# Gates by tanh of half the argument, with a quarter of the row factor applied at the output

**Trace summary.** The page is one execution under the profiler, slowest core; times in us unless marked ns, Lnnn a source line. Parts: engine busy times, 40 slices in busy tenths (PEclk is TensorE's granted clock), DMA queues, the critical chain, the costliest instruction groups (busy, mean ns, idle before and its releaser), DMA issues.

```text
span 570.4 us, 8017 instructions; the slowest of 8 cores (566.7 to 570.4 us)
## 1 busy us (share of the span) xinstructions
PE 553.0 (97%) x3089; PEld 493.6 (87%) x3089; DVE 426.9 (75%) x508; ACT 375.6 (66%) x493; POOL 37.5 (7%) x25
## 2 busy tenths in 40 slices
PE   7999999999999999999989999999999999989994
PEld 7888889999988899899889988998889889968884
DVE  3888566876868978877776785668686767689994
ACT  4865535676677767767765777458646667657784
POOL 0646400000000000000000000000000000000021
PEclk8999999999999999999999999999999999989998
DMA  7996554668566665875565598689788987999972
GB/s 215 319 325 215 172 166 167 209 230 257 185 230 199 208 218 193 255 261 194 188 197 185 188 290 261 219 269 271 227 287 256 281 255 252 295 349 277 338 277 75
DMA packets 38790, 134.83 MB, mean 236 GB/s; under 512 B 4576, under 2 KB 5216, under 8 KB 38624
## 3 DMA queue, kind: packets, MB, share of 16 engines
q1 hardware_dynamic: 37024, 128.54, 70.0%
q10 hardware_dynamic: 1728, 5.78, 3.2%
HBM read 133.25 MB, written 1.05 MB: 235 GB/s over the span
## 4 chain that ended last, share of the span: by engine, by line
PE 88%; ACT 4%; DVE 3%; issue 2%; DMA 1%; ACTq 0%; DVEq 0%
PE ps L885 28%; PE ps L808 18%; PE ps L810 17%; PE ps L809 17%; ACT w_hi L673 2%; PE ps L976 2%; PE ps L997 2%; DMA gain_sb<-gain_in 1%; PE ps L1022 1%; DVE w_lo L678 1%; ACT probs L1230 1%; PE ps L949 1%; PE ps L990 1%; DVE w_lo_late L678 0%; PE ps L962 0%
## 5 line engine op out<-in xcount | busy, mean ns | idle before, releaser
L678 DVE TENSOR_TENSOR w_lo<-raw,w_hi 128x1024 fp32r<-128x1024 f32 (+1 forms) x213 | 263.6, 1261 | 67.2 <-ACT w_hi L673 63.0
L673 ACT ACTIVATE w_hi<-raw 128x1024 fp32r<-128x1024 f32 (+1 forms) x213 | 220.5, 1054 | 97.7 <-PE ps L810 50.3
L808 PE MATMUL ps<-w_hi,x_hi 128*128 128x512 f32 (+1 forms) x341 | 134.9, 396 | 5.3 <-DVE w_lo L665 2.9
L809 PE MATMUL ps<-w_lo,x_hi 128*128 128x512 f32 (+1 forms) x341 | 132.6, 389 | 0.0
L810 PE MATMUL ps<-w_hi,x_lo 128*128 128x512 f32 (+1 forms) x341 | 132.5, 389 | 0.0
L885 PE MATMUL ps<-x_hi,w_hi 128*128 128x320 f32 x384 | 88.2, 311 | 0.0
L885 PE MATMUL ps<-x_hi,w_lo 128*128 128x320 f32 x384 | 87.5, 309 | 0.0
L885 PE MATMUL ps<-x_lo,w_hi 128*128 128x320 f32 x384 | 87.4, 309 | 0.0
L808 PEld LDWEIGHTS ps<-w_hi,x_hi 128*128 128x128 f32 x341 | 64.7, 190 | 19.0 <-DVE x_lo L1572 3.1
L810 PEld LDWEIGHTS ps<-w_hi,x_lo 128*128 128x128 f32 x341 | 64.6, 189 | 13.4
L809 PEld LDWEIGHTS ps<-w_lo,x_hi 128*128 128x128 f32 x341 | 64.8, 190 | 11.1
(11 more groups left out here) (154 smaller groups left out, 648.5 us busy)
## 6 DMA issues: line engine op xcount, KB each, us to landing
raw<-weights_in SPq DMA_DIRECT2D x212, 512.0 KB, 6.1
raw_late<-weights_in SPq DMA_DIRECT2D x15, 512.0 KB, 9.7
x_land<-x_t_in SPq DMA_DIRECT2D x15, 320.0 KB, 13.5
bias_a<-place_a_in ACTq DMA_DIRECT2D x7, 640.0 KB, 6.7
residual<-x_own_in SPq DMA_DIRECT2D x1, 1024.0 KB, 9.7
bias_a<-place_a_in SPq DMA_DIRECT2D x1, 640.0 KB, 9.0
bias_b<-place_b_in SPq DMA_DIRECT2D x1, 512.0 KB, 9.7
bias_b<-place_b_in ACTq DMA_DIRECT2D x1, 512.0 KB, 7.9
```

Of the source, the lines that this page charges most:

```text
L673: nc.scalar.activation(w_hi[:, g % SPLIT, part], raw_piece(g)[:, part], ACT.Copy).then_inc(hi_ready, 1)
L678: nc.vector.tensor_tensor(lo_piece(g)[:, part], raw_piece(g)[:, part], w_hi[:, g % SPLIT, part].bitcast(F32), ALU.subtract).then_inc(lo_re ...
L808: nc.tensor.matmul(out_ap, s_hi, m_hi, start=first, stop=False, skip_group_check=shared)
L809: nc.tensor.matmul(out_ap, s_hi, m_lo, start=False, stop=False, skip_group_check=shared)
```

**Starting point.**

- time, median of 3 runs: 571.95 us (570.85 to 572.79)
- time of the profiled execution: 572.2 us
- its span on the slowest core: 570.4 us (all cores 566.7 to 570.4)
- TensorE busy: 553.0 us, 97%
- VectorE busy: 426.9 us, 75%
- ScalarE busy: 375.6 us, 66%
- TensorE idle from 290 to 302 us: 12.00 - 10.56 = 1.44 us
- TensorE idle from 500 to 510 us: 10.00 - 7.64 = 2.36 us
- granted clock, mean over the span: 0.990 (all cores 0.990 to 0.996)

**Reference program.**

```python
def reference(x, norm_gain, w_in, rel_bias_a, t5_bias, sinks_b, w_branch_a, w_branch_b, w_out, final_gain):
        h = rmsnorm(x, norm_gain)
        proj = h @ w_in
        q_a, k_a, v_a, z_a, q_b, k_b, v_b, z_b, g_a, g_b = jnp.split(
            proj, list(np.cumsum(IN_WIDTHS)[:-1]), axis=-1)
        att_a = chunked_relbias_attention(
        ...
        u_a = (jax.nn.silu(z_a) * att_a) @ w_branch_a
        att_b = sliding_window_sink_gqa(
        ...
        u_b = (jax.nn.silu(z_b) * att_b) @ w_branch_b
        mixed = jax.nn.sigmoid(g_a) * u_a + jax.nn.sigmoid(g_b) * u_b
        x = x + mixed @ w_out
    return rmsnorm(x, final_gain)
```

**Patch.** The identity is sigmoid(a) = (1 + tanh(a / 2)) / 2. The gates compute tanh of r/2 times the projection, and VectorE adds 1 in the same instruction that multiplies. The halves and, for z, the factor r are left out there: z is twice what it was without r, and the mix is four times what it was without r. Both are made up for by r/4 where the output leaves PSUM.

```diff
+        rms_half = small[:, 3:4]
+        rms_quarter = small[:, 4:5]
...
-                        nc.scalar.activation(tok[:, :], G, ACT.Sigmoid, scale=rms_own).then_inc(z_sig_ready, 1)
+                        nc.scalar.activation(tok[:, :], G, ACT.Tanh, scale=rms_half).then_inc(z_tanh_ready, 1)
...
-                        nc.scalar.activation(sig[:, mixer, r], G, ACT.Sigmoid, scale=rms_own).then_inc(group_taken, 1)
+                        nc.scalar.activation(gate[:, mixer, r], G, ACT.Tanh, scale=rms_half).then_inc(group_taken, 1)
...
+                        nc.vector.tensor_scalar(rms_half, rms_own, 0.5, None, ALU.mult)
+                        nc.vector.tensor_scalar(rms_quarter, rms_own, 0.25, None, ALU.mult)
...
-                    nc.vector.scalar_tensor_tensor(tok[:, :], G, rms_own, tok[:, :], ALU.mult, ALU.mult).then_inc(group_taken, 1)
+                    nc.vector.scalar_tensor_tensor(tok[:, :], tok[:, :], 1.0, G, ALU.add, ALU.mult).then_inc(group_taken, 1)
...
-                    nc.vector.tensor_tensor(sig[:, B, r], O, sig[:, B, r], ALU.mult).then_inc(block_taken, 1)
+                    nc.vector.scalar_tensor_tensor(gate[:, B, r], gate[:, B, r], 1.0, O, ALU.add, ALU.mult)\
+                        .then_inc(block_taken, 1)
...
-                    nc.vector.tensor_tensor(tok[:, :], O, sig[:, A, r], ALU.mult).then_inc(block_taken, 1)
+                    nc.vector.scalar_tensor_tensor(tok[:, :], gate[:, A, r], 1.0, O, ALU.add, ALU.mult).then_inc(block_taken, 1)
...
-                    nc.vector.tensor_tensor(sig[:, A, r], ps[:, U_BANKS[r]], sig[:, A, r], ALU.mult).then_inc(u_taken, 1)
+                    nc.vector.scalar_tensor_tensor(gate[:, A, r], gate[:, A, r], 1.0, ps[:, U_BANKS[r]], ALU.add, ALU.mult)\
+                        .then_inc(u_taken, 1)
...
-                    nc.vector.tensor_tensor(y_flat[:, OUT_COLS[r]], ps[:, Y_BANKS[r], :out_width(r)],
-                                            residual_flat[:, OUT_COLS[r]], ALU.add).then_inc(y_added, 1)
+                    nc.vector.scalar_tensor_tensor(y_flat[:, OUT_COLS[r]], ps[:, Y_BANKS[r], :out_width(r)], rms_quarter,
+                                                   residual_flat[:, OUT_COLS[r]], ALU.mult, ALU.add).then_inc(y_added, 1)
```

More of the change, by code:

```diff
@@ L444, in build @@
         w_hi = sb("w_hi", [P, SPLIT, COLS], F32R)
-        sig_at = place[0]
-        sig = sb("sig", [P, 2, OUT_BLOCKS, HALF])
+        gate_at = place[0]
+        gate = sb("gate", [P, 2, OUT_BLOCKS, HALF])
         v_two = sb("v_two", [P, SPAN, 2, 2, HEAD_DIM], F32R)
-        sig_end = place[0]
+        gate_end = place[0]
         land_at = place[0]
@@ L483, in build @@
         part_b = sb("part_b", [P, HALF // 2], where=[p_at + 4 * 4 * HALF])
-        here = [sig_at]
+        here = [gate_at]
         v_first_two = sb("v_first_two", [P, SPAN, 2 * EARLY_PAIRS, 2, HEAD_DIM], F32R, where=here)
-        assert here[0] <= sig_end
-        here = [sig_at]
+        assert here[0] <= gate_end
+        here = [gate_at]
         square = sb("square", [P, 2, CTX], where=here)
@@ L583, in build @@
         group_taken = sem("group_taken")
-        z_sig_ready = sem("z_sig_ready")
+        z_tanh_ready = sem("z_tanh_ready")
         kv_taken = sem("kv_taken")
@@ L1037, in run @@
                     for u in range(HALF // P):
-                        mm = nc.tensor.transpose(T[:, u * P:(u + 1) * P], sig[:, A, r, u * P:(u + 1) * P], ident[:, :])
+                        mm = nc.tensor.transpose(T[:, u * P:(u + 1) * P], gate[:, A, r, u * P:(u + 1) * P], ident[:, :])
                     mm.then_inc(turned, 1)
@@ L1394, in run @@
                     n = s[1]
-                    dve.wait_ge(z_sig_ready, [g for g, w in enumerate(GROUPS) if w[0] == "z"].index(n) + 1)
-                    nc.vector.scalar_tensor_tensor(tok[:, :], G, rms_own, tok[:, :], ALU.mult, ALU.mult).then_inc(group_taken, 1)
+                    dve.wait_ge(z_tanh_ready, [g for g, w in enumerate(GROUPS) if w[0] == "z"].index(n) + 1)
+                    nc.vector.scalar_tensor_tensor(tok[:, :], tok[:, :], 1.0, G, ALU.add, ALU.mult).then_inc(group_taken, 1)
                 elif name == "own_turn":
@@ L1524, in run @@
                     dve.wait_ge(group_taken, GROUPS.index(("gate", A, r)) + 1)
-                    nc.vector.tensor_tensor(tok[:, :], O, sig[:, A, r], ALU.mult).then_inc(block_taken, 1)
+                    nc.vector.scalar_tensor_tensor(tok[:, :], gate[:, A, r], 1.0, O, ALU.add, ALU.mult).then_inc(block_taken, 1)
                     dve.wait_ge(block_taken, before(BLOCKS, s) + 1)
-                    nc.vector.tensor_tensor(sig[:, B, r], sig[:, B, r], tok[:, :], ALU.add).then_inc(part_mixed, 1)
+                    nc.vector.tensor_tensor(gate[:, B, r], gate[:, B, r], tok[:, :], ALU.add).then_inc(part_mixed, 1)
                 elif name == "u_out":
@@ L1537, in run @@
                         dve.wait_ge(block_taken, before(BLOCKS, ("bb_out", r)) + 1)
-                    nc.vector.tensor_tensor(sig[:, A, r], sig[:, A, r], sig[:, B, r], ALU.add).then_inc(mixed_ready, 1)
+                    nc.vector.tensor_tensor(gate[:, A, r], gate[:, A, r], gate[:, B, r], ALU.add).then_inc(mixed_ready, 1)
                 elif name == "y_out":
```

**Outcome.** About level: a run takes 0.42% less time than it did.

The changed kernel took 569.31 us (median of 7 runs, 568.16 to 572.81), the kernel before 572.16 us in the same comparison: a ratio of 0.9958, with a 95% interval of 0.9943 to 0.9973. By the ratio that is 2.4 us less (0.0042 of 572.16), between 1.5 and 3.3 us by the interval; the two medians lie 2.85 us apart.

What follows compares the result with a forecast made beforehand. TensorE was taken to bound the kernel, busy 553.0 of 570.4 us. Stall savings of 2.4 us, plus 0.3 for slow first matmuls, less under 0.1 on VectorE, gave 2.6 us less: 569.3 us, range 567.3 to 572.2.

Steps and rivals of the forecast that it cites:

- Tanh and Exp share a table: Gates and softmax on ScalarE: Tanh shares Exp's function table, so 15 table loads become one or two.
- 17 to 18 us off ScalarE: ScalarE's busy time falls by 17 to 18 us through fewer 1.283 us loads; activation arithmetic keeps its length.
- Most of it off the path: Little of ScalarE's saving lies on the path; only stalls of TensorE that a load can have caused count, 2.4 us.
- The sum, 2.6 us: Net gain on the whole kernel: savings at TensorE's stalls less the cost of longer VectorE instructions, 2.6 us.
- 1.3 us for the first gate group: TensorE's 1.4 us stall until the first gate group leaves PSUM, a load directly ahead of its activation: 1.3 us saved.
- 0.7 for a split weight piece: Three TensorE waits for a split weight piece, 1.4 us together, some caused by loads: 0.7 us saved.
- 0.4 for softmax weights: TensorE's 0.5 us stall for softmax weights: 0.4 us saved.
- 0.3 for slow first matmuls: The first matmul behind a stall takes 0.50 us in place of 0.39; 0.3 us added to the saving.
- 0.1 off: Last output block: its longer two-operation VectorE instruction is on the path, costing under 0.1 us.
- The cost on VectorE: Two-operation form about 749 ns against 684; ten instructions about 0.06 us longer, two tiny products 0.15 us each, meeting slack.
- The time, 569.3 us: Whole changed kernel: 569.3 us, range 567.3 to 572.2, with chance 0.63 of faster by over 0.3%.

Runs made afterwards that it cites:

- The function alone: Tanh in place of Sigmoid in both activations of the kernel before, nothing else, so gates are tanh of the whole argument; 569.11 us, ratio 0.995.

**Why the prediction held, and where its sum was short.**

The main cause: with Tanh the gates share ScalarE's function table with the softmax, 14 of 15 table loads go, and five of those stood where TensorE had to wait behind them. The function alone, put into the kernel before, took 569.11 us where the kernel before took 572.04, and shortened TensorE's work from the first transposed group to the last matmul (the stretch, below) by 3.4 us, from 460.1 to 456.7 us; the whole change shortened it by 3.2 us. Both are read from cores that kept the full clock.

**Tanh and Exp share a table: right.** The loads for gates and softmax went from 15 to 1. The Trainium skill says it too: in "ScalarE: Activation LUTs", section "Table sets: the hidden batching unit", tanh is listed with exp and also with sigmoid. The traces agree with both: with Sigmoid at the first gate group and Tanh at the others, the second gate group, with no Exp between it and the first, had no load either.

**17 to 18 us off ScalarE: right.** 375.6 - 358.5 = 17.1 us over the spans of two different cores, and 14 loads of 1.283 us are 18.0. Within the stretch alone, core 6 against core 6, ScalarE was busy for 315.19 us before and 297.44 us after, 17.75 us less. The Trainium skill, in the same page ("ScalarE: Activation LUTs", section "What ACT_TABLE_LOAD costs"), gives 1283 ns for a load and about 1380 ns more for a drain at each switch. The load's length agrees, but no such drain stands in this trace, and the measurement decides. Core 5 of the kernel before, in the order of time (start us, us, engine, line, op, idle before), at the first gate group:

```profile
297.01 0.19 ACT L1230 ACTIVATION_READ_ACCUMULATOR probs<-probs,small 128x1 f32 x1
...
297.21 1.28 ACT L1186 ACT_TABLE_LOAD   x1
...
298.50 0.69 ACT L1186 ACTIVATE sig<-ps,small 128x512 f32<-128x512 f32 x1
...
299.25 0.50 PE L808 MATMUL ps<-w_hi,x_hi 128*128 128x512 f32 x1 [1.44 <-ACT sig L1186]
```

The load begins 0.01 us after the softmax work and the activation follows at its end. In the changed kernel, on core 5 too, the activation begins 0.09 us after the start of the last softmax instruction instead:

```profile
293.38 0.19 ACT L1232 ACTIVATION_READ_ACCUMULATOR probs<-probs,small 128x1 f32 x1
293.47 0.67 ACT L1188 ACTIVATE gate<-ps,small 128x512 f32<-128x512 f32 x1
```

From the start of the last softmax instruction to that of the gate activation it is 298.50 - 297.01 = 1.49 us before and 0.09 us after: the 1.40 us that the load cost at this place.

**Most of it off the path: right.** Removing 18.0 us of loads shortened the stretch by 3.2 us. Moving the load ahead of the first gate group on to the second one, with the same number of loads, shortened the stretch by 1.5 us; removing the five loads behind 340 us shortened it by 0.3 us. The other three of the five places (0.3, 0.6 and 0.5 us) had no run of their own; they are told by where they stand, 3 to 5 us behind the start of a load. Nothing that was saved came back at a later wait: the lead over the kernel before was still whole at the last matmul.

**The sum, 2.6 us: this is the step that was short.** It took 1.3 us for the first gate group, 0.7 for a split weight piece, 0.4 for softmax weights, 0.3 for slow first matmuls, and 0.1 off. Against that, the starts of TensorE's instructions on core 6 give 1.4 us at the first gate group, 0.5 at a weight piece at 231 us and 0.6 at the softmax weights, 2.5 us where the sum had 2.7 (the longest of the waits for weight pieces, 0.7 us, had no load shortly ahead of it and stayed); and 0.3 us each at two places that were not in the sum at all, at 129 and 350 us. They stood in no row of TensorE's waits for matmuls, because a matmul of 512 columns is recorded with 0.39 us but the next one starts 0.23 us after it, so 0.16 us of each gap is covered by the record before. TensorE's matmuls in the kernel before, core 6, near 350 us, behind the load at 345.68 us:

```profile
349.33 0.39 PE L809 MATMUL ps<-w_lo,x_hi 128*128 128x512 f32 x1
349.56 0.39 PE L810 MATMUL ps<-w_hi,x_lo 128*128 128x512 f32 x1
349.93 0.50 PE L808 MATMUL ps<-w_hi,x_hi 128*128 128x512 f32 x1
350.27 0.40 PE L809 MATMUL ps<-w_lo,x_hi 128*128 128x512 f32 x1
```

Here 0.37 us and then 0.34 us pass between starts in place of 0.23 each: 0.25 us lost, with no idle time shown. The row of the weight load in the same place does show a wait, for a split weight piece:

```profile
349.93 0.19 PEld L808 LDWEIGHTS ps<-w_hi,x_hi 128*128 128x128 f32 x1 [0.40 <-DVE w_lo L678]
```

**The cost on VectorE: too high in the gates, right at the output.** The prediction put 0.06 us more on each of ten instructions, from a row of 749 ns. That row is the old z product, which reads the row factor from memory, and the new gate instructions don't. With a constant in the instruction the gate and z instructions took 680 to 684 ns, no more than the plain product, and the z product itself fell from 749 to 684 ns. The output instructions, which read the row factor from memory, took 741 ns in place of 679, and the last one, with 256 columns, 480 in place of 418. ScalarE took up that last block 0.52 us after the instruction began, in place of 0.46 (core 6): 0.06 us on the path. With the VectorE part alone (Sigmoid put back) the kernel took 571.89 us, where the kernel before took 572.04, a ratio of 0.9988 (0.9965 to 1.001), and TensorE's stretch was within 0.1 us of the old one.

**The time, 569.3 us: right, with luck in how close it came.** The stretch gained 3.2 us, 0.5 more than the 2.7 us that the sum had for it, but the ratio of the times says 2.4 us (1.5 to 3.3). Three things that vary from core to core and run to run lie on top, and the slowest core shows the worst of them. The first transposed group began between 97.2 and 101.8 us on the eight cores after the change (97.7 to 101.1 before it). From the start of the last matmul to the end it took 7.6 to 8.5 us before and 7.7 us after on six cores; it took 9.2 and 9.3 us on the other two, which in the profiled execution ran at a granted clock of 0.81 from 507 us on. And on some cores the clock fell for a few us near 505 us, at a cost of 1.7 us: on five of eight before, and after on one of those six. This fall does not explain the gain: with the function alone it came on seven of eight cores, and the time was still 569.11 us. How much of the 0.8 us between 3.2 and 2.4 is due to these three was not settled; the interval allows for all of it.

**What to carry to other kernels.**

Where two functions alternate on ScalarE, look for a form of one that lives in the other's table; here the identity's constant fitted into VectorE instructions that ran anyway, and cost nothing there. Price each load by what waits behind it and not by its length: removing 14 loads was worth 3.2 us here, and 1.4 to 1.5 of that was at one of them. A cheap test is to move a load and leave their number alone. Size small stalls of a full TensorE by the distance between starts, since the rows of waits leave out 0.16 us of a wait behind a matmul of 512 columns and miss short ones whole; the rows of the weight loads can show these.

**What the runs showed of the hardware.**

On VectorE, an instruction that adds 1.0 and multiplies, with a PSUM operand, takes as long as a plain product: 680 ns against 684 for 128x512. One with a scalar from memory takes about 60 ns more: 741 ns at the output, and 749 ns for the z product of the kernel before, which took 684 ns once it had a constant in place of the factor.

After the same wait of 2.36 us near 502 us (from 501.92 to 504.28 us on core 0), TensorE's clock fell on some cores and not on others. Before the change, from 504 to 509 us (busy us of the engines, then the granted clock, DMA share, GB/s), core 6, and then core 0:

```profile
504.00:509.00 5.00, 4.34 (x20) 3.57 (x21) 4.37 (x7) 2.59 (x3) 0.00 (x0) 1.00 1.02 308
```

```profile
504.00:509.00 5.00, 4.72 (x14) 3.77 (x15) 3.90 (x6) 1.20 (x3) 0.00 (x0) 0.66 0.99 329
```

Matmul starts on core 0 are 0.43 us apart from 505.3 to 508.3 us, in place of 0.23: the lower level, 1.2 GHz, granted for about 3 us behind the wait. It cost 1.7 us (460.1 us for the stretch on core 6, 559.5 - 97.7 = 461.8 us on core 0). The wait of 1.44 us at the first gate group was followed by no such fall: from 285 to 320 us the granted clock was 1.00 on all eight cores.
